# Down projections and the first output projection taken by rows of the weight, and its first unit placed inside attention

## The chip, the cores and the metric

One program runs on all 8 cores of a Trainium2 chip, in one launch. The metric is the device time of the slowest core in microseconds; lower is better. Each core computes its own 64 of 512 tokens, with 4 neighbours on each side (72 columns), and repeats what all need.

## The reference

```python
def hybrid_mixer(...):            # layer 0
    p = h @ w_in
    # gated DeltaNet in chunks, both directions, over context and latent tokens
    a_lat = dn_output(o_lat, gate, dn_norm)
    # 8 query heads over 2 key heads, q and k normed and rotated
    b_lat = blocked_attention(q_lat, k_all, v_all)
    return concatenate([a_lat, b_lat]) @ w_out

def short_conv_mixer(h, w_in, conv_w, w_out):   # layer 1
    gate_b, gate_c, xt = jnp.split(h @ w_in, 3, axis=-1)
    return (gate_b * dwconv(gate_c * xt, conv_w)) @ w_out

def conv_ffn(h, w_up, conv_w, w_down):          # both layers
    a, v = jnp.split(h @ w_up, 2, axis=-1)
    return (jax.nn.silu(dwconv(a, conv_w)) * v) @ w_down

# each layer:
    x = x + mod[2] * rms_norm(mixer(h), norm_mix_post)
    h = modulate(rms_norm(x, norm_ffn_pre), mod[3], mod[4])
    x = x + mod[5] * rms_norm(conv_ffn(h), norm_ffn_post)
```

The model width is 1024, the feed-forward's inner width 2816, the sequence 512 latent and 256 context tokens, everything float32. The six modulation vectors of a layer are products of `silu(c)` with `mod_w`.

## The kernel before

All tensors are kept turned, features on the partitions, 8 blocks of 128 (`KC`), tokens in the columns (`NQ` = 72). There is one instruction stream for each engine, written out by hand, with counting semaphores between them. SP issues all loads, in one fixed list; each waits until its place is free.

**First part, to about 388 us.** Input projections, the DeltaNet's triangular inverses (an elimination by VectorE, L1631 and L1634, on blocks gathered by ScalarE at L1245 and transposed at L1619) and a scan of six steps over pairs of chunks. Ten modulation vectors are computed meanwhile from 80 blocks of `mod_w` of 512 KB. The first 40 go through `mod_load` (L433), ScalarE and GpSimd, which adds them up in two buffers `mod_acc` at 34K and 42K of the working region; TensorE turns each sum into a column in `mod_columns` (L571), five vectors in all (`MOD_EARLY`). The other 40 (`MOD_PE` on) go through `pe_load` (L447) into seven places `pe_blk` and through TensorE (`mod_block`, L561). Blocks 40 to 44 are consumed ahead of 45 to 47, which stand straight before the turned products that lead to the scan; the rest lie inside the scan's steps. Places 5 and 6 of `pe_blk` share slot 0 of the projection's weights, so SP's load of block 45 waits for the projection's tile 20. Behind block 46 SP loads the cosine and sine tables, and then block 47.

**Attention.** For each half r of the query heads: `att_scores(r)` on TensorE (L914), `largest` on VectorE (L1770), the maxima turned on TensorE, `row_max` (L1775), the row maxima spread over the partitions (`max_rows`, L933), `lowered` (L1781, L1786) subtracting them on VectorE, `exponentials` on ScalarE (L1323), and `att_out(r)` on TensorE (L950), first the sums, then the values. `att_scores(0)` stands in the scan's last step behind both `scores`; `att_scores(1)` behind the norms of the DeltaNet's output (`delta_out`, L1888 to L1895). The output projection follows `att_out(1)`.

**The weight stream, from about 431 us.** The remaining weights, 96 units, come through a ring of 17 places of 1 MiB (`unit`, L514): 4 of `w_out`, 22 and 16 of the first feed-forward's up and down projections, 12 and 4 of the short convolution's, 22 and 16 of the second feed-forward's. A load into a place waits until TensorE has used the unit 17 before it (`tile_b`). Units hold two column tiles of 128 outputs over all 8 feature blocks, 8 KB on each partition; a down unit holds half of one column tile, 11 of 22 blocks, 704 KB, 5.5 KB on each partition. Every product goes through `mm_halves`, whose two matmuls of 64 outputs are L531 and L532; a float32 matmul shows as two instructions in the trace, so a full unit has 64 matmuls and 64 weight loads, a down unit 44.

A feed-forward is `up_down`: 11 groups of two up units (gate and value), with the convolution on VectorE (L1458), SiLU on ScalarE, and the product into `mid`; then, behind all of them, 8 down tiles of two units each, in two alternating banks:

```python
for t in range(KC):
    ytile_free(j, t)
    for part in range(2):
        ...
    if t:
        square_sum(j, t - 1)
boundary(j)
```

After each tile ScalarE squares it (L1339) and scales it by the norm's weight (L1340); TensorE adds the squares up one tile later. `boundary(j)` adds the last, ScalarE takes the root (L1347), VectorE the reciprocal (`rstd_post`, L1917), the residual and the next norm follow, and with them the next stage's input `h_win`. There are four boundaries: after `w_out`, each feed-forward, and the short convolution's output.

Of the kernel before, what the change touches and what calls it, by code (L numbers as in the profile page):

```python
# [6 lines left out]
F32 = mybir.dt.float32  # L7
# [53 lines left out]
DOWN_K = FC // 2  # L61
B_WOUT = 0
B_UP0 = B_WOUT + D_MODEL // UW
B_DOWN0 = B_UP0 + 2 * D_FF // UW
B_SCIN = B_DOWN0 + 2 * KC
B_SCOUT = B_SCIN + 3 * D_MODEL // UW
B_UP1 = B_SCOUT + D_MODEL // UW
B_DOWN1 = B_UP1 + 2 * D_FF // UW
B_UNITS = B_DOWN1 + 2 * KC
# [12 lines left out]
def hybrid_trunk(nc, A, out):  # L82
    ctx = ExitStack()
    with ctx:
# [24 lines left out]
        warm = place("warm", 1)  # L109
# [12 lines left out]
        def region(name, cols, at, dt=F32):  # L122
# [38 lines left out]
                  enumerate([x_at + 4 * K, x_at + 8 * K, slot_at[2], slot_at[4], slot_at[4] + 4 * K, slot_at[0], slot_at[0] + 4 * K])]  # L161
# [9 lines left out]
        oT = view(place("oT", HEADS * NQ, F32, slot_at[1]), "p (h t) -> p h t", t=NQ)  # L171
# [30 lines left out]
        Vt = view(region("Vt", NT * P, 104), "p (n t) -> p n t", t=P)  # L202
# [6 lines left out]
                enumerate([slot_at[i] for i in (0, 2, 3, 4, 5)] + [R + K * a for a in (0, 8, 16, 24, 56, 64, 72, 80)]  # L209
                          + [slot_at[1]] + [R + K * a for a in (32, 40, 48)])]  # L210
# [146 lines left out]
        GROUPS_FFN, GROUPS_SC = FC // 2, KC // 2  # L357
# [16 lines left out]

        def scores_of(g):
            return PS[:, 2 * g * 512:(2 * g + 2) * 512].rearrange("p (b x) -> p b x", b=2)[:, :, 0:3 * 2 * NQ]

        def max_bank(g, n, o=0):
            return bank(5 if g else 7, n, 256 + o)

        IS_DOWN = [B_DOWN0 <= u < B_SCIN or u >= B_DOWN1 for u in range(B_UNITS)]

        def tiles_until(u, r=1):

            return sum(1 if d else 2 for d in IS_DOWN[:u]) + (1 if IS_DOWN[u] else r + 1)

# [12 lines left out]
        def ytile(t):  # L399

            return bank(4 + t % 2, NQ)

# [3 lines left out]
        def _(sp):  # L406
# [28 lines left out]
            def pe_load(i):  # L435
# [7 lines left out]
                elif i == MOD_PE + 5:  # L443
                    sp.wait_ge(sem("tile"), 2 * (U_SPLIT + 5))
# [1779 lines left out]
```

## Time and profile before

| what | value |
|---|---|
| time, median of 3 runs | 721.78 us (719.96 to 721.87) |
| profiled execution | 715.65 us |
| its span on core 0 | 712.9 us (all cores: 699.0 to 713.2) |
| TensorE busy on core 0 | 548.9 us, 8980 matmuls |
| VectorE, ScalarE, GpSimd busy | 303.5, 234.0, 146.7 us |
| DMA | 158.87 MB, mean 223 GB/s |
| granted TensorE clock, mean of the span | 0.888 on core 0 |

The profile is of one execution, and each time in the rows is counted from the start of its span. The busy times overlap; they don't add up to the span. Cores differ by up to 14 us, since each starts with its own windows and chunks.

### The profile page before, as it was taken

The numbers are of one execution on the slowest core, as the hardware profiler recorded it, in microseconds if no ns is written. First come the engines' busy times: TensorE is split into PE (matmuls) and PEld (weight loads), VectorE is DVE, ScalarE is ACT, GpSimd is POOL, SyncE is SP. The second block draws the span as 40 slices with busy tenths as digits, with TensorE's granted clock in tenths as the row PEclk, the third lists the DMA queues.
The fourth block names the chain that finished last, engine by engine and source line by source line (L and its number), as shares of the span: only waits on it lengthen the run. The fifth ranks groups of instructions, "written<-read, shape, count | busy, mean of one in ns | idle before, by whom it ended". The sixth has DMA issues, their size and how long they took to land.

```text
span 712.9 us, 19878 instructions; the slowest of 8 cores (699.0 to 713.2 us)
## 1 busy us (share of the span) xinstructions
PE 548.9 (77%) x8980; PEld 490.8 (69%) x8980; DVE 303.5 (43%) x733; ACT 234.0 (33%) x496; POOL 146.7 (21%) x94
## 2 busy tenths in 40 slices
PE   1439969899965496898999967778776676687796
PEld 0117759898865375787888857778766675687786
DVE  0439445064489968975644462312200311222201
ACT  2315385885684661101112233211101210321112
POOL 1100034726643642135532200000000000000000
PEclk9968998699987786889999969889989899889999
DMA  8961736446618890043662599998999999788830
GB/s 241 337 203 45 198 127 207 119 177 196 233 60 311 250 314 30 1 136 125 215 237 85 194 321 335 331 352 312 294 322 341 342 341 323 286 266 278 279 131 19
DMA packets 30468, 158.87 MB, mean 223 GB/s; under 512 B 3760, under 2 KB 4528, under 8 KB 19504
## 3 DMA queue, kind: packets, MB, share of 16 engines
q1 hardware_dynamic: 30384, 157.61, 66.6%
q8 instruction: 70, 1.15, 0.7%
q14 instruction: 14, 0.11, 0.1%
HBM read 157.30 MB, written 0.29 MB: 221 GB/s over the span
## 4 chain that ended last, share of the span: by engine, by line
PE 55%; DVE 16%; issue 10%; DMA 8%; ACT 7%; SPq 3%; POOL 1%; DVEq 0%; POOLq 0%
PE ps L531 17%; PE ps L532 15%; DMA w_raw<-in_hyb 7%; DVE blocks_inv L1634 3%; DVE sub_prod L1631 3%; PE ps L561 3%; PE ps L820 2%; PE ps L675 2%; PE ps L843 2%; ACT blocks L1245 1%; PE ps L822 1%; PE ps L571 1%; PE ps L538 1%; PE ps L539 1%; PE ps L540 1%
## 5 line engine op out<-in xcount | busy, mean ns | idle before, releaser
L531 PE MATMUL ps<-h_win,ring 128*64 128x72 f32 x1792 | 133.0, 242 | 20.9 <-issue 14.9
L531 PEld LDWEIGHTS ps<-h_win,ring 128*64 128x64 f32 x1792 | 130.0, 152 | 23.6 <-issue 23.6
L532 PE MATMUL ps<-h_win,ring 128*64 128x72 f32 x1792 | 133.1, 242 | 16.4 <-issue 16.4
L532 PEld LDWEIGHTS ps<-h_win,ring 128*64 128x64 f32 x1792 | 129.9, 152 | 17.1 <-issue 17.1
L2003 POOL TENSOR_TENSOR mod_acc<-mod_acc,mod_blk 128x1024 f32<-128x1024 f32 x35 | 83.0, 2373 | 138.5 <-ACT mod_blk L1204 135.3
L532 PE MATMUL ps<-mid,ring 128*64 128x72 f32 x704 | 50.5, 234 | 11.8 <-issue 11.8
L532 PEld LDWEIGHTS ps<-mid,ring 128*64 128x64 f32 x704 | 48.8, 144 | 9.3 <-issue 9.3
L531 PEld LDWEIGHTS ps<-mid,ring 128*64 128x64 f32 x704 | 48.7, 144 | 7.3 <-issue 7.3
L531 PE MATMUL ps<-mid,ring 128*64 128x72 f32 x704 | 50.4, 234 | 3.8 <-issue 3.8
L1458 DVE SCALAR_TENSOR_TENSOR gate<-ps,vec,gate 128x71 f32<-128x71 f32 x88 | 21.6, 287 | 66.3 <-ACT gate L1368 65.5
L1204 ACT ACTIVATE mod_blk<-mod_blk,cvec 128x1024 f32<-128x1024 f32 x35 | 38.9, 1139 | 15.0 <-DMA mod_blk<-in_mod_w 15.0
L1917 DVE RECIPROCAL rstd_post<-rstd_post 128x72 f32<-128x72 f32 x4 | 2.4, 602 | 93.2 <-ACT rstd_post L1347 93.2
L1634 DVE TENSOR_TENSOR blocks_inv<-blocks_inv,sub_prod 128x31 f32<-128x31 f32 (+15 forms) x62 | 38.3, 618 | 2.1
L1368 ACT ACTIVATE gate<-ps,vec 128x72 f32<-128x72 f32 x44 | 11.7, 316 | 81.1 <-PE ps L532 81.1
L1339 ACT ACTIVATE squares<-ps 128x72 f32<-128x72 f32 x32 | 7.4, 230 | 93.2 <-PE ps L532 93.2
L1631 DVE TENSOR_TENSOR sub_prod<-blocks_inv,blocksT 128x31 f32<-128x31 f32 (+15 forms) x62 | 33.6, 542 | 0.9
L592 PE MATMUL ps<-mod_raw_a,cvec 128*32 128x512 f32 x64 | 13.1, 944 | 21.6 <-DMA mod_raw_a<-in_mod_w 21.6
L2023 POOL TENSOR_TENSOR dn_xt<-blocksT,const 128x512 f32<-128x512 f32 x12 | 18.3, 1533 | 52.7 <-DVE blocksT L1639 28.4
L675 PE MATMUL ps<-const,dn_small 128*128 128x128 f32 x176 | 25.9, 294 | 4.1 <-DVE S L1704 2.2
L531 PE MATMUL ps<-h_window,q_raw 128*64 128x72 f32 x192 | 16.9, 256 | 14.6 <-DMA q_raw<-in_hyb 10.4
L538 PE MATMUL ps<-h_hi,w_hi 128*128 128x512 f32 x64 | 26.5, 415 | 1.7 <-DVE conv_right L1474 1.7
L531 PEld LDWEIGHTS ps<-h_window,q_raw 128*64 128x64 f32 x192 | 15.6, 163 | 15.9 <-DMA q_raw<-in_hyb 10.7
(298 smaller groups left out, 1337.5 us busy)
## 6 DMA issues: line engine op xcount, KB each, us to landing
ring<-in_up SPq DMA_DIRECT2D x44, 1024.0 KB, 11.5
ring<-in_down SPq DMA_DIRECT2D x32, 704.0 KB, 6.0
mod_blk<-in_mod_w SPq DMA_DIRECT2D x40, 512.0 KB, 6.4
pe_blk<-in_mod_w SPq DMA_DIRECT2D x40, 512.0 KB, 6.1
ring<-in_sc_in SPq DMA_DIRECT2D x12, 1024.0 KB, 11.1
mod_raw_a<-in_mod_w SPq DMA_DIRECT2D x8, 1024.0 KB, 25.6
q_raw<-in_hyb SPq DMA_DIRECT2D x6, 1024.0 KB, 10.1
w_raw<-in_hyb SPq DMA_DIRECT2D x5, 1024.0 KB, 8.8
```

Source lines behind the costliest of these rows:

```text
L531: mm(dst[0:H64], w[:, 0:H64], x, start=start, stop=stop)
L532: return mm(dst[H64:P], w[:, H64:P], x, start=start, stop=stop)
L538: mm(dst, hi, xh[:, k, :], start=k == 0, stop=False)
L561: n = mm(mod_bank[B32 * j:B32 * (j + 1)], cvec[:, k, :], pe_blk[pe_place(i)][:, MW * j:MW * (j + 1)], start=k == 0, stop=k == KC - 1)
L675: i = mm(bank(b, P, h * P), smallv[:, 0, n, 4 * d + h:4 * d + h + 1].to_broadcast([P, P]), C(C_TRI + d), start=True, stop=True)
L820: i = mm(bank(4 + d, P, h * P), vT[:, h, chunk(k)], C(C_NEG), start=True, stop=k < 2)
L1204: nc.scalar.activation((mod_place(i) if k else mod_acc[q % 2])[:, :], mod_place(i)[:, :], ACT.Copy, scale=cvec[:, k, 0:1]).then_inc(sem("m ...
L1458: return V.scalar_tensor_tensor(out=dst, in0=src, scalar=w, in1=dst, op0=ALU.mult, op1=ALU.add)
L1631: V.tensor_tensor(p, x[:, 0:j + 1, j:j + 1].to_broadcast(shape), f[:, j, j + 1:B32].unsqueeze(1).to_broadcast(shape), ALU.mult).then_inc(s ...
L1634: V.tensor_tensor(x[:, 0:j + 1, j + 1:B32], x[:, 0:j + 1, j + 1:B32], p, ALU.subtract).then_inc(sem("elim"), 1)
L2003: G.tensor_tensor(mod_acc[q % 2][:, :], mod_acc[q % 2][:, :], mod_place(i)[:, :], ALU.add).then_inc(sem("mod_sum"), 1)
L2023: G.tensor_tensor(dst[:, :, :].rearrange("p h (q j) -> p h q j", j=B32), a, mask, ALU.mult).then_inc(sem("ex"), 1)
```

## The change

The down projections are cut by rows of the weight: 11 units a feed-forward, each two blocks of 128 rows by all 8 column tiles, 1 MiB. A unit belongs to one group of the up projection and is used behind the next group's up units, so down products run between up products, and all 8 tiles accumulate at once, five in bank 4 and three in bank 5, until the last unit. There are no products of ScalarE tile by tile: it squares five tiles and then three, VectorE scales the same (`weighted`), and all square sums stand at the boundary. The ring has 86 units in all.

`w_out` is cut the same way into four units: the one with the first attention rows comes first and is used between `max_rows(1)` and `att_out(1)`; two with the DeltaNet's rows and the one with the other attention rows follow `att_out(1)`.

For this, attention is moved forward: the values are turned ahead of the scan into banks 4 and 5, `att_scores(0)` stands ahead of the last step's first `scores`, its maxima between that step's operations on VectorE, `att_scores(1)` behind the step, `exponentials(0)` ahead of the output's squares, `attended(0)` ahead of `row_max(1)`, and `delta_out` behind `lowered(1)`. `oT` and `Vt` get other places.

In SP's list, windows 7, 9 and 10 of the query projection come before some of the modulation blocks that preceded them. Places 5 and 6 of `pe_blk` move to those of `mod_acc`, so block 45 waits until the five vectors' columns are done. The first unit of the ring is issued behind the tables and ahead of block 47, the second behind block 55.

```diff
-    enumerate([x_at + 4 * K, ..., slot_at[4] + 4 * K, slot_at[0], slot_at[0] + 4 * K])]
+    enumerate([x_at + 4 * K, ..., slot_at[4] + 4 * K, R + 34 * K, R + 42 * K])]
...
+        OUT_ROWS = [(HEADS, HEADS + 1), (0, 1), (2, 3), (HEADS + 2, HEADS + 3)]
+        def ydown(t):
+            return bank(4 + t // Y5, NQ, t % Y5 * NQ)
...
                 elif i == MOD_PE + 5:
-                    sp.wait_ge(sem("tile"), 2 * (U_SPLIT + 5))
+                    sp.wait_ge(sem("mod_done"), MOD_EARLY)
...
-            for u in range(U_SPLIT + 1, U_G):
+            for u in range(U_SPLIT + 1, U_G + 1):
                 window_unit(u)
-            for i in range(28, 34):
+            for i in range(28, 32):
                 mod_load(i)
-            for u in range(U_G, U_WOUT - 1):
-                window_unit(u)
-            for i in range(34, MOD_PE):
+            window_unit(U_G + 1)
+            for i in range(32, 34):
+                mod_load(i)
+            window_unit(U_AQ)
+            for i in range(34, 36):
                 mod_load(i)
             window_unit(U_WOUT - 1)
-            for i in range(MOD_PE, MOD_PE + 7):
+            for i in range(36, MOD_PE):
+                mod_load(i)
+            for i in range(MOD_PE, MOD_PE + len(pe_blk)):
                 pe_load(i)
...
                 if u == 0:
+                    sp.wait_ge(sem("tile"), 2 * (U_AQ + 1))
+                if u == 1:
+                    sp.wait_ge(sem("Z"), z_count(1, 0, 1))
+                if u == 2:
                     sp.wait_ge(sem("mod_used"), N_MOD - MOD_PE)
-                if u == 1:
+                if u == 4:
                     sp.wait_ge(sem("XF"), 2 * NT)
-                if u == 4:
+                if u == 5:
                     sp.wait_ge(sem("oe"), 2)
-                if u == 13:
+                if u == 14:
                     sp.wait_ge(sem("on"), 2 * HEADS)
-                if u == 14:
                     sp.wait_ge(sem("att_out"), 2)
...
-            for i in range(MOD_PE + 7, N_MOD):
+            unit(0)
+            for i in range(MOD_PE + len(pe_blk), MOD_PE + 2 * KC):
                 pe_load(i)
-            for u in range(B_UNITS):
+            unit(1)
+            for i in range(MOD_PE + 2 * KC, N_MOD):
+                pe_load(i)
+            for u in range(2, B_UNITS):
                 unit(u)
...
+            values_turned()
             for d in range(2):
                 keys_turned(d)
...
                 if not more:
-                    values_turned()
+                    att_scores(0)
                 scores(k)
...
+            pe.wait_ge(sem("att_out"), 1)
+            mixed_part(0)
             att_out(1)
+            for n in (1, 2):
+                pe.wait_ge(sem("on"), HEADS + 2 * n)
+                mixed_part(n)
+            pe.wait_ge(sem("att_out"), 2)
+            mixed_part(3)
...
+            def down_part(f, i, g0):
+                u = down_unit(f, i)
+                unit_in(u)
+                pe.wait_ge(sem("group"), g0 + i + 1)
+                for t in range(KC):
+                    for k in range(2):
+                        n = mm_halves(ydown(t), ring[u % RING][:, k * D_MODEL + t * P:k * D_MODEL + (t + 1) * P], mid[:, 2 * i + k, :],
+                                      start=t % Y5 == 0 and i == k == 0, stop=t in (Y5 - 1, KC - 1) and i == GROUPS_FFN - 1 and k == 1)
...
+            def up_down(f, g0):
                 for i in range(GROUPS_FFN):
                     bank_ready(g0 + i)
                     for part in range(2):
...
+                    if i == 1:
+                        ytile_free(2 * f + 1, 0)
+                    if i:
+                        down_part(f, i - 1, g0)
+                down_part(f, GROUPS_FFN - 1, g0)
+                boundary(2 * f + 1)
...
+            def squares(n):
+                for b in range(2):
+                    act.wait_ge(sem("down_bank"), 2 * n + b + 1)
+                    nc.scalar.activation(sq[:, half_tiles(b), :], ydown_half(b), ACT.Square).then_inc(sem("ysq"), 1)
...
+            def weighted(j):
+                for b in range(2):
+                    dve.wait_ge(sem("ysq"), y_count(j) + b + 1)
+                    V.tensor_tensor(yw[:, half_tiles(b), :], ydown_half(b), bc(post_w[:, j, half_tiles(b)], NQ), ALU.mult).then_inc(sem("yw"), 1)
```

## Rows read from the trace of the kernel before

**Rows 1.** The page's head, and its chain that ended last, by engine.
```profile
span 712.9 us, 19878 instructions; the slowest of 8 cores (699.0 to 713.2 us)
...
PE 55%; DVE 16%; issue 10%; DMA 8%; ACT 7%; SPq 3%; POOL 1%; DVEq 0%; POOLq 0%
```

**Rows 2.** Waits from 440 us on: engine, line, releaser: total us, times, longest.
```profile
PEld ps L531 <- issue: 32.7, 19, 3.2
...
PE ps L532 <- issue: 31.0, 16, 3.6
```

**Rows 3.** Stretches between TensorE's stops; last columns: granted clock, DMA share, GB/s.
```profile
576.90:604.90 28.00, 19.52 (x509) 18.98 (x509) 3.82 (x14) 2.22 (x8) 0.00 (x0) 0.88 0.99 332
583.90:590.90 7.00, 4.22 (x127) 4.07 (x128) 1.30 (x5) 0.89 (x3) 0.00 (x0) 0.95 0.99 339
656.30:676.80 20.50, 16.87 (x510) 16.28 (x510) 5.14 (x20) 3.42 (x12) 0.00 (x0) 1.00 0.87 277
688.00:692.00 4.00, 4.00 (x134) 4.00 (x131) 0.00 (x0) 0.44 (x2) 0.00 (x0) 1.00 0.01 4
```

**Rows 4.** The page's DMA queues: packets, MB, share of 16 engines.
```profile
q8 instruction: 70, 1.15, 0.7%
```

**Rows 5.** DMA packets from 562 to 612 us, then from 640 to 681 us.
```profile
DMA packets 2257, 16.55 MB, mean 331 GB/s; under 512 B 244, under 2 KB 244, under 8 KB 244
...
DMA packets 2257, 11.73 MB, mean 286 GB/s; under 512 B 251, under 2 KB 251, under 8 KB 2116
```

**Rows 6.** The ring's loads at L514: ns to issue, first and last start.
```profile
L514 SPq DMA_DIRECT2D ring<-in_down x32: 327/328/328, 466.8 to 680.1; - x32
```

**Rows 7.** SP's issues before the scan: start us, us.
```profile
235.22 4.98 SPq L447 DMA_DIRECT2D pe_blk<-in_mod_w  x7
...
255.63 6.30 SPq L447 DMA_DIRECT2D pe_blk<-in_mod_w  x8
```

**Rows 8.** The timeline before the scan, TensorE, ScalarE, VectorE: start us, us.
```profile
254.93 3.78 PE L561 MATMUL ps<-pe_blk,cvec 128*32 128x256 f32 x40
...
259.95 1.50 PE L561 MATMUL ps<-pe_blk,cvec 128*32 128x256 f32 x24
...
263.92 3.43 ACT L1245 ACTIVATE blocks<-dn_l 32x128 f32<-32x128 f32 x8
...
267.38 1.25 DVE L1619 STREAM_TRANSPOSE blocksT<-blocks 128x1024 f32<-128x1024 f32 x1 [4.35 <-ACT blocks L1245]
```

**Rows 9.** Stages of the weight stream; columns as in rows 3.
```profile
447.90:480.00 32.10, 25.47 (x615) 25.04 (x617) 7.90 (x39) 6.52 (x19) 0.00 (x0) 0.82 0.99 340
480.00:513.60 33.60, 28.09 (x797) 27.35 (x797) 7.70 (x30) 4.96 (x18) 0.00 (x0) 0.93 0.92 309
513.60:555.60 42.00, 27.45 (x737) 26.61 (x734) 0.30 (x1) 4.74 (x17) 0.00 (x0) 0.92 0.99 329
...
562.60:614.70 52.10, 38.82 (x1051) 38.03 (x1052) 7.43 (x29) 7.79 (x30) 0.00 (x0) 0.90 0.99 336
...
621.80:682.60 60.80, 50.06 (x1408) 48.92 (x1410) 14.82 (x59) 11.70 (x37) 0.00 (x0) 0.92 0.82 269
682.60:706.80 24.20, 23.15 (x738) 23.00 (x735) 0.30 (x1) 4.57 (x16) 0.00 (x0) 1.00 0.07 28
```

**Rows 10.** The chain that ended last, attention's end: start us, us, what.
```profile
400.30 1.67 PE ps L914 x24
...
406.56 0.45 DVE oT L1694
...
421.33 0.32 DVE max_part L1781
...
425.22 5.38 PE ps L950 x48
...
438.35 1.72 issue
...
442.54 0.61 DVE rstd_post L1917
```

More of the change, by code:

```diff
@@ L880, in _, with values_turned @@
             pe.wait_ge(sem("ev_a"), 2 * HEADS)
+            def values_turned():
+                pe.wait_ge(sem("M"), 2 * NT)
+                for n in range(NT):
+                    i = tr(bank(4 + n // 4, P, P * (n % 4)), av[:, n * P:(n + 1) * P], ident)
+                i.then_inc(sem("Vatr"), 1)
             for d in range(2):
@@ L973, in _ @@
                     mod_columns(len(MOD_VECS) - 1)
-                    att_scores(0)
+                    for g in range(A_KV):
+                        max_turned(0, g)
                 if more:
@@ L998, in _ @@
                     keys_turned(k + 3)
-            for g in range(A_KV):
-                max_rows(0, g)
+            att_scores(1)
             for h in range(HEADS):
@@ L1011, in _, with unit_in, mixed_part @@
                 max_rows(1, g)
-            att_out(1)
-            def unit_in(u):
-                pe.wait_ge(sem(f"load{u % RING}"), 16 * (EARLIER[u % RING] + u // RING + 1))
+            def unit_in(u):
+                n = ring_sem(u)
+                pe.wait_ge(sem(f"load{n}"), 16 * (EARLIER[n] + u // RING + 1))
+            def mixed_part(n):
+                unit_in(B_WOUT + n)
+                for t in range(KC):
+                    if n == 0 and t == Y5:
+                        pe.wait_ge(sem("ml"), 4)
+                    for k, c in enumerate(OUT_ROWS[n]):
+                        i = mm_halves(ydown(t), ring[(B_WOUT + n) % RING][:, k * D_MODEL + t * P:k * D_MODEL + (t + 1) * P], mix[:, c, :],
+                                      start=t % Y5 == 0 and n == k == 0, stop=t in (Y5 - 1, KC - 1) and n == 3 and k == 1)
+                    if n == 3 and t in (Y5 - 1, KC - 1):
+                        i.then_inc(sem("down_bank"), 1)
+                if n < 3:
+                    i.then_inc(sem("tile_b"), 1)
+            pe.wait_ge(sem("att_out"), 1)
+            mixed_part(0)
+            att_out(1)
+            for n in (1, 2):
[3 more added lines that the diff above has]
+            mixed_part(3)
             def wcol(u, k, r):
@@ L1323, in exponentials @@
                 nc.scalar.activation(p, p, ACT.Exp, scale=HD ** -0.5).then_inc(sem("expd"), 1)
+            for g in range(A_KV):
+                exponentials(0, g)
             act.wait_ge(sem("oe"), 2)
@@ L1807, in _ @@
                 intra(k)
+                if not more:
+                    for g in range(A_KV):
+                        largest(0, g)
                 eliminate_more(1)
@@ L1816, in _ @@
                 V.tensor_tensor(vnb[1][:, :, :], pbank(5), per(6, CHUNK_ORDER[1][s], 1), ALU.mult).then_inc(sem("vn1"), 1)
+                if not more:
+                    for g in range(A_KV):
+                        row_max(0, g)
                 intra(k + 1)
@@ L1826, in _ @@
                     rope(s - 1)
-                if not more:
-                    for g in range(A_KV):
-                        largest(0, g)
                 out_part(k)
@@ L1838, in _ @@
                     late_normed(6)
+                if not more:
+                    for g in range(A_KV):
+                        lowered(0, g)
                 out_part(k + 1)
```

177 lines of the change are left out of this document (91 added, 86 removed).

## The prediction

> **What bounds the kernel now.** I read the page first. Its head gives the span, 712.9 us on core 0, and the chain that ended last gives TensorE 55% and "issue" 10% [rows 1]: a tenth of the path is time in which an engine waited for nothing that the profile names. The change touches the last 300 us most, so I listed the waits from 440 us on. The largest that stand before TensorE's own instructions are again "issue", at L531 and L532, the two halves of every product of the streamed weights: 32.7 us before weight loads, 31.0 us before matmuls, up to 3.6 us each [rows 2]. No wait for a load of the ring is among them. So TensorE is not waiting for weights there, and yet it stops.
>
> Then I cut the stream into windows. A look at single stretches shows the period: 583.9 to 590.9 us holds 127 matmuls and 128 weight loads, 7.0 us, and the four such stretches from 576.9 to 604.9 take 28.0 us; from 656.3 to 676.8 four take 20.5 us; and 134 matmuls from 688 to 692, with the DMA engines idle, take 4.0 us [rows 3]. Between two stops lie 128 matmuls and 128 weight loads, 256 instructions. The instruction queue moved 70 packets, 1.15 MB, so 16.4 KB each [rows 4], 64 bytes for each of 256 instructions. The stop is the wait for the next block of instructions, and it is long when the DMA engines are full: 7.0 us a block at a share of 0.99, 5.1 us at 0.87, about 4.0 us at 0.01 [rows 3]. A unit of 1 MiB is 64 matmuls, half a block, so without stops it costs 2.08 us (128 matmuls at 688 to 692's spacing, with a little for its ends).
>
> What differs between the 7.0 and the 5.1? The share, and also what is in the queue. From 562 to 612 us units of 1 MiB are loading, 16.55 MB in 2257 packets, 244 of them under 8 KB. From 640 to 681 us units of 704 KB are loading, 11.73 MB in 2257 packets, 2116 of them under 8 KB [rows 5]. The down projection's units are 5.5 KB on each partition, all others 8 KB. The first was issued at 466.8 us, the last at 680.1 us [rows 6].
>
> **A, the loads before the scan.** The changed list has SP wait for the sums of the fifth modulation vector before the blocks 45 and 46, and puts the cosine and sine tables and the first unit of the ring ahead of block 47. Before, seven blocks were issued from 235.22 us, the tables behind them, and 47 at 255.63 us [rows 7]. TensorE finished the fifth vector's columns at 254.9, took what had landed, and reached the last block at 259.95 to 261.45 [rows 8]. Now 45 and 46 (0.5 MiB each), two tables (0.25 each), the unit (1) and 47 (0.5) follow that moment: 3.0 MiB. At 340 GB/s [rows 9] a MiB takes 3.08 us, so 9.2 us, and with 0.7 us to the first issue and about 1.5 us for the last to land (estimate: block 47, issued at 255.63, was in use by 259.95 to 261.45, so 0.5 MiB takes at most 5.8 us from issue to use, 1.5 of it transfer [rows 7, 8]) the last block is there at 266.3 and its products end at 266.7: +5.3. Behind it on TensorE stand the turned products and the norms' sums; behind those ScalarE's gathers (263.92 to 267.35) and VectorE's transpose at 267.38, after 4.35 us of waiting for them [rows 8]. The scan's elimination on VectorE starts from that transpose, so the delay goes through. Cover: none that I see; the values' turning and ScalarE's copy of it, moved in here, lie in the same wait and cost nothing. On SP the window loads, brought ahead of some modulation blocks, wait for nothing new; behind the new wait stand only the loads counted here, and behind unit 1's wait on the scan's start blocks 56 on, used far later. The earlier loads of window 9 and 10 give some cores back up to 2 us. I take +5.0; bounds 0 (the blocks come sooner than I count) and +6.
>
> **C, attention's end.** Before: last output added at 406.56 to 407.0, VectorE lowers, normalizes, and only then starts the second half's maxima; from its last maximum's copy (421.33) to the products of the second half (425.22) are 3.9 us, these take 5.4 us to 430.6, and all four units follow, with a stop of 1.72 us in them; the rstd stands at 442.54 [rows 10]. After: the first half's maxima and its lowering now lie between the last step's operations, so the outputs come later, by about 2 us (estimate: half of what the like of it takes in the second half, 3.9): 409.0. Scores 1.7 [rows 10]: 410.7. First attention product, same kind as the 5.4: 416.1. Turning and row maxima, about 1.3: 417.4. Lowering and exponentials 3.9: 421.3; the first unit, 2.1 us, lies in that. Second product 5.4: 426.7. Three units, 6.2: 432.9. One stop: 434.6. Squares, their sum, root: 1.4: 436.0. That is −6.5. What is left out is one unit, one wait for all eight norm products, and half of VectorE's queue. Bounds −3.5 (two stops of 3 us instead of one of 1.7) and −10 (the outputs not later, both products at full clock).
>
> **B, the stream.** The matmuls are the same: 16.5 blocks for each feed-forward. What changes is what loads beside them. All ring loads are now 8 KB on a partition.
> - First up projection, second half, 480 to 513.6: 797 matmuls, 6.2 blocks, 33.6 us, 5.40 each, with down units loading. The first half, with up units loading, took 32.1 us for 615, 4.8 blocks, 6.68 each [rows 9]. At 6.68: +8.0.
> - First down projection, 513.6 to 555.6: 737 matmuls, 5.76 blocks, 7.3 each, up-type units loading already [rows 9]. It loses the eight square sums among the products. At 7.0: −1.7.
> - Short convolution: 52.1 us for 8.2 blocks [rows 9], same loads, same order: 0.
> - Second feed-forward: before 60.8 + 24.2 = 85.0 us [rows 9]. The ring holds 17 units, so the last load is issued when the last 17 are still to be used. Of 33 units 16, eight blocks, run beside loads: at 6.84 (between 6.68 and 7.0) 54.7 us. The last 17 run alone: 8.5 x 4.16 = 35.4 us. Together 90.1: +5.1.
> Sum +11.4. Bounds: below, if the fetch wait follows the share and not the packets, 0; if in addition all blocks of the second feed-forward run at 5.4, −6; above, 7.0 in every block, f0 115.5 against 107.7 and f1 91.4 against 85.0 with nothing back: +14.
>
> The rows show a block of 128 matmuls at 7.0 us beside a full queue of 8 KB pieces, at 5.1 beside shorter ones and at 4.0 beside none [rows 3]. "DMA: Bandwidth & Descriptors" of the Trainium skill, section Queues, rings and completion order, says that each DMA engine turns from one queue to another only at whole packets; by that a fetch waits longer behind bulk pieces of 8 KB, which speaks against this change, and the trace agrees in sign; by that rule the sum stays as it is. "Runtime: NRT & Kernel Launch" of the Trainium skill, section Instruction fetch mechanics, says that the code comes in blocks of 16 KiB, 256 instructions, the next fetched while one runs. The trace agrees on the size, 16.4 KB a packet, not on the cover, 7.0 us against 4.0; by that rule B would be 0 and the total that of rival 2.
>
> **D, the boundaries.** ScalarE's 8 small squares and 8 scaled copies a stage become 2 squares there and 2 products on VectorE, all of them behind the last matmul of their half, and the eight square sums all stand at the boundary. The last square now covers three tiles where it covered one, and three square sums, not one, follow it. The trace has no square of three tiles; the whole of the end with one (the stop's end at 440.07 to the reciprocal at 442.54) is 2.5 us [rows 10], most of it the tile's own products. I take a tenth of that, 0.3 us, at each of three boundaries inside the stream: +0.9. Bounds 0 and +2.
>
> **Sum.** 5.0 − 6.5 + 11.4 + 0.9 = +10.8 on the profiled execution's span of 712.9 us (its time is 715.65, 6.1 under the median of the three timed runs). On the median, 721.8: 732.6.
>
> **Rivals.**
> 1. Faster. The fetch wait doesn't know packets: it follows the bytes that stand in the queue, and these are nearly the same (81.3 MiB issued from 407 to 680 before, 80 after), so B is 0; and A is covered by cores that were late for other reasons. Then −6.5 + 0.9: 716.2. For it: the share, too, differs between the fast and slow blocks (0.87 and 0.99), so packets and share aren't told apart by one pair. Against: 480 to 513.6 has a share of 0.92 and 5.40 us, close to the 0.99 of its neighbour at 6.68. It decides if blocks beside loads stay at 5.5 us or below where the share is under 0.95. Chance 0.20.
> 2. No change. B is 0 but A is paid: −0.6, so 721.2. It decides if neither up projection gets slower.
> The Trainium skill's rule that fetches are covered (above) comes out here as well. Chance 0.12.
> 3. More. Every block with loads beside it at 7.0, the tail only −3.5, A 5.3: 5.3 − 3.5 + 14.2 + 0.9 = +16.9, 738.7. For it: 7.3 a block in the first down stage. Chance 0.15.
> 4. The forecast, 0.53: its own range 726 to 737.
>
> **Numbers.** Slower by over 0.3% (2.2 us, about what a measurement of this kernel tells from no change): forecast and rival 3, 0.68. Within: 0.12. Faster: 0.20. The range, 717 to 741, leaves out 0.1 to 0.2 at rival 1 and the far end of rival 3.
>
> **What would show it.** Blocks of 127 or 128 matmuls at 6.7 to 7.0 us in both feed-forwards while the ring loads, and a DMA share over 0.9 up to about 690 us; last 17 units at about 2.1 us each; "issue" before L531 and L532 above the present sums, by some 12 us; a wait of TensorE on a modulation block just before the turned products, and the transpose some 5 us later; the first rstd of the stream 6 us earlier measured from the last output. I am wrong if up blocks stay at 5.4 us, if the transpose stays at 267, or if "issue" falls, for instance because interleaved down units leave holes in the queue.

## The result: 1.6% slower, as forecast

The changed kernel takes 732.46 us, the median of 4 runs (729.62 to 734.10); the kernel before, beside it on the same chip, 720.87 us (719.88 to 721.87). The ratio is 1.0163, 95% interval 1.0124 to 1.0202. The forecast was 732.6, slower. In some executions of either kernel one die shows a lower granted clock and the time is some per cent longer; the medians given for the experiments count these, the ratios leave them out.

That agreement is closer than the reasoning deserves, as the rest shows: the place of the loss was right, the term before the scan was 5.0 us where 7.0 were lost, and the mechanism that I gave for the largest term was wrong.

The page of the changed kernel, core 5, the slowest, its head and the chain that ended last; the profiled execution took 734.10 us:

```profile
span 732.2 us, 19838 instructions; the slowest of 8 cores (712.7 to 732.2 us)
...
PE 55%; DVE 14%; issue 10%; DMA 9%; ACT 7%; SPq 3%; POOL 1%; DVEq 0%; ACTq 0%; POOLq 0%
```

"issue" has the same tenth of the path as before [rows 1]. The waits from 440 us on, as in [rows 2]; the two halves of a product are now L579 and L580:

```profile
PEld ps L579 <- issue: 35.0, 17, 3.8
PE ps L579 <- issue: 32.7, 13, 3.6
...
PE ps L580 <- issue: 23.5, 15, 2.5
```

Before the matmuls of both halves these are 56.2 us. The same two rows before were 53.3: 31.0 at L532 [rows 2] and this one:

```profile
PE ps L531 <- issue: 22.3, 13, 2.8
```

So "issue" rose by 2.9 us, where the forecast had some 12. Nothing waits for a load of the ring here either. The stages, as in [rows 9] (columns: the stretch and its length, busy time and count of TensorE, its weight loads, VectorE, ScalarE and GpSimd, granted clock, DMA share, GB/s); core 5 runs 6 us behind the core 0 of [rows 9] at the first feed-forward and 19 at the end of the second:

```profile
453.40:569.50 116.10, 84.98 (x2116) 82.79 (x2118) 16.43 (x71) 13.61 (x40) 0.00 (x0) 0.81 0.99 336
569.50:577.10 7.60, 3.45 (x68) 3.02 (x64) 4.36 (x16) 2.77 (x9) 0.00 (x0) 0.67 0.70 291
577.10:629.20 52.10, 45.28 (x1050) 44.50 (x1052) 7.37 (x29) 7.73 (x30) 0.00 (x0) 0.73 0.89 298
629.20:636.40 7.20, 2.85 (x46) 2.35 (x42) 4.00 (x15) 2.88 (x10) 0.00 (x0) 0.61 0.65 196
636.40:689.40 53.00, 40.21 (x1089) 39.43 (x1091) 8.63 (x35) 7.37 (x22) 0.00 (x0) 0.90 0.87 292
689.40:725.80 36.40, 33.90 (x1032) 33.81 (x1027) 6.49 (x26) 6.24 (x18) 0.00 (x0) 0.95 0.13 43
...
475.30:516.00 40.70, 29.45 (x764) 28.62 (x764) 5.14 (x20) 3.42 (x12) 0.00 (x0) 0.84 1.00 336
516.00:569.00 53.00, 37.35 (x904) 36.42 (x905) 5.98 (x22) 5.38 (x15) 0.00 (x0) 0.77 0.99 336
```

The first feed-forward, 453.4 to 569.5, takes 116.1 us where the three rows of before sum to 107.7 [rows 9]. In the steady stretch from 475.3 to 516.0, six blocks, a block takes 6.8 us at a DMA share of 1.00; before, the second half of the up projection had blocks of 5.4 [rows 9]. From 516 to 569, where the granted clock is 0.77, 904 matmuls take 53.0 us, 7.5 a block. The short convolution has 52.1 us in both. The second feed-forward is 53.0 + 36.4 = 89.4 us against 85.0. The two inner boundaries take 7.6 and 7.2 us; before, from the ends of the stages in [rows 9], 7.0 and 7.1.

Before the scan, SP's issues, then TensorE's work on the last blocks of the modulation and VectorE's transpose, as in [rows 7] and [rows 8]:

```profile
236.72 16.94 SPq L481 DMA_DIRECT2D pe_blk<-in_mod_w  x7
253.71 0.42 SPq L531 DMA_DIRECT2D cosT<-in_cos  x1
254.17 0.96 SPq L532 DMA_DIRECT2D sinT<-in_sin  x1
255.17 1.49 SPq L558 DMA_DIRECT2D ring<-in_w_out  x1
256.70 3.28 SPq L481 DMA_DIRECT2D pe_blk<-in_mod_w  x5
...
251.98 3.75 PE L609 MATMUL ps<-pe_blk,cvec 128*32 128x256 f32 x40
...
260.95 1.08 PE L609 MATMUL ps<-pe_blk,cvec 128*32 128x256 f32 x8 [2.40 <-DMA pe_blk<-in_mod_w]
268.16 1.08 PE L609 MATMUL ps<-pe_blk,cvec 128*32 128x256 f32 x8 [6.12 <-DMA pe_blk<-in_mod_w]
...
276.46 1.25 DVE L1701 STREAM_TRANSPOSE blocksT<-blocks 128x1024 f32<-128x1024 f32 x1 [4.83 <-ACT blocks L1321]
```

The blocks' load stands from 236.72, over the new wait, to 253.71; the tables, the unit and block 47 follow. TensorE has the columns done at 251.98 and waits 2.40 us for block 46 and 6.12 us for block 47. Attention's end, from the chain, as in [rows 10]:

```profile
433.89 3.16 PE ps L1001 x48
442.68 2.99 issue
...
447.78 0.61 DVE rstd_post L2005
```

One core of one execution is a thin base, since cores differ by up to 20 us. The table has the means over the 8 cores of each profiled execution, in us, from the starts of the instructions in the traces; e3 to e12 are the experiments of the next section. "Columns to turned" runs from the end of the fifth vector's columns to the first turned product; "to scan" and "scan" go on from there to the last scan step's first residual, "to first root" from it to ScalarE's first root of the stream; the next three from root to root; "issue" sums TensorE's issue waits between first and last root.

| kernel | columns to turned | to scan | scan | to first root | feed-forward 0 | short conv. | feed-forward 1 | issue |
|---|---|---|---|---|---|---|---|---|
| before | 6.9 | 22.3 | 110.3 | 47.8 | 112.9 | 59.7 | 91.8 | 51.5 |
| changed | 13.9 | 22.6 | 111.9 | 41.9 | 123.2 | 57.9 | 96.8 | 54.4 |
| e3 loads put back | 9.4 | 22.2 | 111.6 | 41.7 | 124.0 | 56.9 | 97.1 | 54.1 |
| e4 old down units | 14.0 | 22.9 | 111.8 | 38.9 | 117.4 | 60.0 | 92.2 | 50.6 |
| e8 both | 9.1 | 21.9 | 111.5 | 40.7 | 115.6 | 59.8 | 92.0 | 53.6 |
| e11 before, padded | 7.4 | 22.2 | 112.0 | 47.6 | 121.3 | 61.8 | 101.8 | 69.5 |
| e12 paced | 8.8 | 22.0 | 111.8 | 40.0 | 146.7 | 81.3 | 167.3 | 14.0 |

From before to changed: +7.0, +0.3, +1.6, −5.9, +10.3, −1.8, +5.0, in sum +16.5 us. The profiled execution before, 715.65 us, is quicker than all timed runs of its kernel, and the changed one, 734.10, is the slowest of its four, so this sum is larger than the 11.6 us between the medians; the signs and the order of the terms are what it is good for. The granted clock differs too: over the three stages its means are 0.90, 0.86 and 0.95 before and 0.84, 0.81 and 0.88 in the changed kernel, so part of the +10.3 and +5.0 may be the clock's.

### The profile page after: what moved, and what is told of

Same layout as the page of the kernel before. It is cut to its first block, busy times and chain, and to the rows that moved or that the text cites. A ratio compares the mean times of both kernels' runs of the same rounds, so it can differ in the third digit from the quotient of the medians.

```text
span 732.2 us, 19838 instructions; the slowest of 8 cores (712.7 to 732.2 us)
## 1 busy us (share of the span) xinstructions
PE 568.3 (78%) x8980; PEld 509.2 (70%) x8980; DVE 305.7 (42%) x739; ACT 225.9 (31%) x454; POOL 146.2 (20%) x94
## 4 chain that ended last, share of the span: by engine, by line
PE 55%; DVE 14%; issue 10%; DMA 9%; ACT 7%; SPq 3%; POOL 1%; DVEq 0%; ACTq 0%; POOLq 0%
PE ps L579 18%; PE ps L580 15%; DMA w_raw<-in_hyb 7%; DVE sub_prod L1713 3%; DVE blocks_inv L1716 3%; PE ps L609 2%; PE ps L870 2%; PE ps L723 2%; PE ps L893 2%; DMA pe_blk<-in_mod_w 2%; ACT blocks L1321 1%; PE ps L872 1%; PE ps L619 1%; PE ps L586 1%; PE ps L587 1%
## 5 line engine op out<-in xcount | busy, mean ns | idle before, releaser
L579 PE MATMUL ps<-h_win,ring 128*64 128x72 f32 x1792 | 141.8, 249 | 23.3 <-issue 17.4
L580 PE MATMUL ps<-h_win,ring 128*64 128x72 f32 x1792 | 141.6, 249 | 15.5 <-issue 15.5
L579 PEld LDWEIGHTS ps<-h_win,ring 128*64 128x64 f32 x1792 | 137.6, 158 | 20.8 <-issue 20.8
L580 PEld LDWEIGHTS ps<-h_win,ring 128*64 128x64 f32 x1792 | 137.4, 158 | 20.9 <-issue 20.9
L579 PE MATMUL ps<-mid,ring 128*64 128x72 f32 x704 | 56.6, 245 | 10.0 <-issue 10.0
L580 PE MATMUL ps<-mid,ring 128*64 128x72 f32 x704 | 56.8, 246 | 8.0 <-issue 8.0
L580 PEld LDWEIGHTS ps<-mid,ring 128*64 128x64 f32 x704 | 53.6, 154 | 10.7 <-issue 10.7
L579 PEld LDWEIGHTS ps<-mid,ring 128*64 128x64 f32 x704 | 53.4, 154 | 8.5 <-issue 8.5
L1716 DVE TENSOR_TENSOR blocks_inv<-blocks_inv,sub_prod 128x31 f32<-128x31 f32 (+15 forms) x62 | 36.3, 585 | 2.1
L609 PE MATMUL ps<-pe_blk,cvec 128*32 128x256 f32 x320 | 23.7, 418 | 9.4 <-DMA pe_blk<-in_mod_w 9.4
L579 PE MATMUL ps<-h_window,q_raw 128*64 128x72 f32 x192 | 16.5, 251 | 15.6 <-DVE qT L1540 15.1
L723 PEld LDWEIGHTS ps<-const,dn_small 128*128 128x128 f32 x176 | 23.9, 210 | 5.2 <-DVE S L1786 2.4
L579 PEld LDWEIGHTS ps<-h_window,q_raw 128*64 128x64 f32 x192 | 15.0, 157 | 16.8 <-DVE qT L1540 15.4
```

The costliest lines, as they stand in the source:

```text
L579: mm(dst[0:H64], w[:, 0:H64], x, start=start, stop=stop)
L580: return mm(dst[H64:P], w[:, H64:P], x, start=start, stop=stop)
L609: n = mm(mod_bank[B32 * j:B32 * (j + 1)], cvec[:, k, :], pe_blk[pe_place(i)][:, MW * j:MW * (j + 1)], start=k == 0, stop=k == KC - 1)
L723: i = mm(bank(b, P, h * P), smallv[:, 0, n, 4 * d + h:4 * d + h + 1].to_broadcast([P, P]), C(C_TRI + d), start=True, stop=True)
L1716: V.tensor_tensor(x[:, 0:j + 1, j + 1:B32], x[:, 0:j + 1, j + 1:B32], p, ALU.subtract).then_inc(sem("elim"), 1)
```

## The experiments

Each was run beside the kernel before on its chip; ratios are to that. On the chip of e1 to e4 these kernels and the one before had like granted clocks (means of a run 0.85 to 0.89 and 0.86 to 0.88), so the clock does not explain the ratios there.

**e1, e2: pieces of 4 KB.** The forecast's largest term rested on the size of the pieces in the queue, 8 KB against 5.5. So the pieces were cut, in the changed kernel (e1) and in the one before (e2), with the same number of loads:

```diff
-   sp.dma_start(ring[u % RING][:, :], src).then_inc(...)
+   sp.dma_start(ring[u % RING][:, :].rearrange("p (k c) -> p k c", k=2), src.rearrange("k p c -> p k c")).then_inc(...)
```

> The changed kernel, with every load of the ring cut into two pieces of 4 KB on each partition where it was one of 8 KB; same bytes, same number of loads, same waits. Theory (a fetch of the next instruction block waits behind the bulk pieces, longer behind long ones): the blocks of 128 matmuls beside loads fall from 7.1 us to about 5.1 to 5.7, the sum of the issue waits in the stream falls by a third or more, and the time falls until the loads themselves bound it: 80 MiB at 3.1 us from 413 us on, and 43 us behind the last, about 705 us of span against 732, a ratio to the kernel before of about 0.975 to 0.985. Rival (the wait follows the DMA engines' busy share, whatever the size of the pieces): the share stays at 0.99, the blocks stay at 7.1 us, and the time stays within 0.5% of the changed kernel's 732.

> The kernel before, with its ring loads cut in two in the same way (8 KB into two of 4 KB, the down units' 5.5 KB into two of 2.75 KB). Theory: the stretches that took 7.0 us a block (first half of the first up projection, first down projection, short convolution) go to 5.1 to 5.7; about 20 such blocks, so 25 us, of which the loads' own rate gives back some: about 700 us, ratio 0.97. Rival (share alone): 721, ratio 1.00.

Measured: e1 732.32 us, ratio 1.0131 (1.0076 to 1.0186); e2 721.81, ratio 1.0013 (0.9984 to 1.0042). Nothing moved. The theory was wrong in both, and the wait for one fetch can be looked at by itself. In the changed kernel TensorE resumes at 489.8 us, on core 5; the next packet of the instruction queue starts at 494.65, takes 0.9 us, and TensorE resumes 1.5 us behind it, at 497.1, having stood for 2.4 us. What the DMA engines moved from resuming to that packet, and then the packet itself:

```profile
DMA packets 219, 1.61 MB, mean 331 GB/s; under 512 B 23, under 2 KB 23, under 8 KB 23
...
q8 instruction: 1, 0.02, 5.5%
```

The same stretch between a resumption and the fetch in e1:

```profile
DMA packets 397, 1.53 MB, mean 344 GB/s; under 512 B 23, under 2 KB 23, under 8 KB 397
```

And in the kernel before, beside the down units' loads:

```profile
DMA packets 150, 0.74 MB, mean 273 GB/s; under 512 B 19, under 2 KB 19, under 8 KB 150
```

4.9 us and 1.61 MB in 219 packets; 4.5 us and 1.53 MB in 397 packets; 2.7 us and 0.74 MB in 150 packets. Between the first two, nearly twice the packets for nearly the same bytes in nearly the same time: the length of a packet is not what a fetch waits for.

**e3: the loads before the scan put back.** Block 47 ahead of the tables and the first unit:

```diff
-            sp.dma_start(cosT[:, :], A["cos"])...
-            sp.dma_start(sinT[:, :], A["sin"])...
-            unit(0)
-            for i in range(MOD_PE + len(pe_blk), MOD_PE + 2 * KC):
+            pe_load(MOD_PE + len(pe_blk))
+            sp.dma_start(cosT[:, :], A["cos"])...
+            sp.dma_start(sinT[:, :], A["sin"])...
+            unit(0)
+            for i in range(MOD_PE + len(pe_blk) + 1, MOD_PE + 2 * KC):
```

> The changed kernel, with the two tables and the first unit of the ring issued behind modulation block 47, not ahead of it. Theory (the 1.5 MiB ahead of block 47 hold up the turned products before the scan, and all of it passes on): the first turned product comes 7 us after the fifth vector's columns, not 14, the scan starts 6 to 7 us earlier, and the time is 725 to 727. Rival (the new wait for the columns is what costs, the loads ahead of block 47 are nothing): at most 2 us earlier, 731. Second rival (the stream is bound by its own loads, so an earlier scan gives nothing): the scan earlier, the end not.

Measured: 727.65 us, ratio 1.0090 (1.0048 to 1.0133), against 1.0163 for the changed kernel; the two intervals just overlap, and e1, the changed kernel with other pieces on this chip, had 1.0131. The three loads ahead of block 47 cost 4.5 of the 7.0 us between columns and turned products (13.9 to 9.4 in the table); 2.5 stay. I put them down to the new wait, from what core 4 shows (no run was made without it); SP's issues and TensorE's blocks:

```profile
252.96 2.49 SPq L481 DMA_DIRECT2D pe_blk<-in_mod_w  x3
...
256.44 0.95 SPq L554 DMA_DIRECT2D ring<-in_w_out  x1
...
252.86 3.79 PE L609 MATMUL ps<-pe_blk,cvec 128*32 128x256 f32 x40
...
261.48 1.08 PE L609 MATMUL ps<-pe_blk,cvec 128*32 128x256 f32 x8 [2.97 <-DMA pe_blk<-in_mod_w]
263.52 1.08 PE L609 MATMUL ps<-pe_blk,cvec 128*32 128x256 f32 x8 [0.96 <-DMA pe_blk<-in_mod_w]
```

Blocks 45, 46 and 47 all leave at 252.96 or later, where 45 and 46 were long under way before [rows 7], and TensorE waits 2.97 us for 46 and 0.96 for 47.

**e4, e8: the old down units.** The changed kernel with the down projections as before, 704 KB, behind all up units (e4), and with the loads of e3 as well (e8). What is left of the change in e8 is the attention part, the first output projection by rows, the new wait and the reordered window loads. e4 puts back three things at once: the size of the down units, their place in the order, and the squares tile by tile; e11 takes the size by itself.

```diff
-                    if i:
-                        down_part(f, i - 1, g0)
-                down_part(f, GROUPS_FFN - 1, g0)
+                for t in range(KC):
+                    ytile_free(j, t)
+                    for part in range(2):
+                        u = (B_DOWN1 if f else B_DOWN0) + 2 * t + part
+                        ...
+                    if t:
+                        square_sum(j, t - 1)
```

> The changed kernel with the down projections of the kernel before: units of one column tile's half, 704 KB, behind all up units, squares and scaling tile by tile; the loads' order, the attention part and the first output projection by rows stay as changed. Theory (the down units' shape is what made the two feed-forwards 10.3 and 4.9 us longer): the span from the first rstd to the last returns to 264 us, the time to 719 to 721. Rival (the feed-forwards are longer because the ring's loads start and end otherwise, with the loads' order and the attention part): they stay at 278 us in sum, and the time at 731.

> The attention part and the first output projection alone: the changed kernel with the down projections of the kernel before, and with tables and first unit behind block 47. By the parts so far (the first output projection's rstd 5.9 us earlier after the last scan step, the loads' order then costing 1 to 3 us, the changed down units gone): 716 to 720, below the kernel before. Rival (what attention's part gives is taken back by the first feed-forward, whose loads were issued no earlier): 721 to 724.

Measured: e4 724.18 us, ratio 1.0045 (1.0012 to 1.0079); e8 714.92, ratio 0.9995 (0.9963 to 1.0026), where the kernel before took 716.29 on its chip. So the new down projections are worth 1.2% of the 1.6 (0.9 if e1 stands for the changed kernel on e4's chip), the three loads 0.5 to 0.7; each is a difference of two ratios that are known to 0.3 to 0.4%. The second feed-forward of e4, core 1, is that of before, 5.6 us a block and a DMA share of 0.81:

```profile
627.30:687.80 60.50, 48.59 (x1378) 47.27 (x1378) 13.84 (x56) 11.11 (x35) 0.00 (x0) 0.94 0.81 263
687.80:712.40 24.60, 23.21 (x741) 23.12 (x739) 1.01 (x5) 4.81 (x17) 0.00 (x0) 1.00 0.14 45
```

e8 isn't told from no change, so the rival has it by the ratio. In the table a gain of 7.1 us up to the first root is there (47.8 to 40.7), but 2.2 us before the scan, 1.2 in it and 2.7 in the first feed-forward take most of it back.

**e5, e6, e7: smaller loads, by partitions.** Down units had been smaller loads as well as smaller pieces. So each load was cut in two (e5) and four (e6), and in four in the kernel before (e7):

```diff
+   for part in range(0, P, P // 4):
+       sp.dma_start(ring[u % RING][part:part + P // 4, :], src[part:part + P // 4, :]).then_inc(...)
```

> The changed kernel, each ring load of 1 MiB issued as two loads of 512 KB, 64 partitions each, still 8 KB on a partition. Pieces of 4 KB changed nothing (wait before a fetch 4.4 us, block 6.9 us, as with 8 KB), and the down units' 704 KB had waits of 3.2 us. Theory, new (a fetch waits until the load that the DMA engines are at, and the next, are through; what counts is the size of one load, not of its pieces: 4.4 us for 1 MiB, 3.0 for 704 KB): the wait falls to about 2.2 us, the block to 5.0, the issue waits of the first feed-forward from 32 to about 20 us, and the time to 705 to 718, where the loads' own rate begins to bound it. Rival (the wait follows the busy share or the bytes that stand in the queue): same wait, same 731.

> As the last, in four loads of 256 KB, 32 partitions each. Theory (size of one load): the wait about 1.1 us, blocks of 4.3 to 4.5 us where the weights are there; then the weights are late, TensorE waits for loads of the ring for the first time, and the stream takes 80 MiB at 3.1 us plus 43: about 705. Rival (share or bytes in the queue): same wait, same 731.

> The kernel before, its ring loads in four parts of 32 partitions. Theory: as the last, 81.3 MiB at 3.1 us from 407 us on, then the last 16 small units, 33 us: about 692 of span, 700 us of time, ratio 0.97. Rival: 721.

Measured: e5 829.92 us (814.78 to 832.24), with 716.29 beside it, and no ratio; e6 831.35, ratio 1.1616 (1.1561 to 1.1672); e7 818.94, ratio 1.1456 (1.1391 to 1.1520). A miss of a kind that neither theory had: loads that cover a part of the partitions are slow. One wait for a fetch in e6, core 0:

```profile
DMA packets 261, 1.40 MB, mean 226 GB/s; under 512 B 90, under 2 KB 90, under 8 KB 90
```

226 GB/s with the engines fully busy, where the changed kernel has 331. The wait grew to 6.2 us, but the bytes are again 1.4 MB. That is the finding: wait times rate stays. Why the rate fell is open.

**e9, e10: smaller loads, all partitions.** The clean form of the last: two loads of 4 KB a partition, and four of 2 KB.

```diff
+   cols = src.shape[1] // 2
+   for part in range(2):
+       sp.dma_start(ring[u % RING][:, part * cols:(part + 1) * cols], src[:, part * cols:(part + 1) * cols]).then_inc(...)
```

> The changed kernel, each ring load of 1 MiB as two loads of all 128 partitions with 4 KB on each. So far the wait of an instruction fetch times the rate of the loads is the same number of bytes, about 1.45 MB: 4.4 us at 335 GB/s with pieces of 8 KB or of 4 KB in one load, 6.1 to 6.4 us at 230 GB/s with loads of 64 or 32 partitions. Only the down units, 5.5 KB a partition, had less: 3.0 us, 1.0 MB. Theory (what stands ahead of a fetch is a fixed number of partition rows of a load, 11 or 12 on each DMA engine, whatever their length): the wait halves to 2.2 us, blocks of 4.8 to 5.2 us, time 705 to 715. Rival (a fixed number of bytes stands ahead of it while the queue is full, and the down units' blocks were quicker because the queue had holes): wait 4.4 us, time 732.

> As the last, four loads of 2 KB a partition. Theory (rows): wait about 1.1 us, no more stops, TensorE waits for the ring's loads; 705. Rival (bytes): wait 4.4 us, 732, or more if loads of 2 KB rows are slower.

Measured: e9 735.17 us, ratio 1.0231 (1.0128 to 1.0333); e10 732.51, ratio 1.0209 (1.0111 to 1.0307). Both came out as the rival had it. One wait in e9, core 4, 5.2 us:

```profile
DMA packets 464, 1.70 MB, mean 326 GB/s; under 512 B 50, under 2 KB 50, under 8 KB 464
```

Over all waits in the streams of the 8 cores, medians, from the packets' records; "full" is a busy share of the engines above 0.97 during the wait:

| kernel | load, piece | wait for the fetch | moved meanwhile | waits |
|---|---|---|---|---|
| before, full | mixed | 4.40 us | 1.52 MB | 137 |
| before, share 0.80 to 0.97 | mostly 704 KB, 5.5 KB | 2.8 us | 0.8 MB | 76 |
| changed, share 0.80 to 0.97 | 1 MiB, 8 KB | 4.5 us | 1.4 MB | 42 |
| changed, full | 1 MiB, 8 KB | 4.50 us | 1.51 MB | 178 |
| e1, full | 1 MiB, 4 KB | 4.44 us | 1.48 MB | 202 |
| e9, full | 512 KB, 4 KB | 4.19 us | 1.45 MB | 188 |
| e10, full | 256 KB, 2 KB | 4.18 us | 1.37 MB | 183 |
| e6, full | 256 KB, 32 partitions | 6.36 us | 1.43 MB | 277 |
| e11, full | 1 MiB, 8 KB | 4.44 us | 1.50 MB | 218 |

Beside a full queue a fetch waits while 1.4 to 1.5 MB of loads go by, whatever the loads look like. The busy share alone does not set the wait: at 0.80 to 0.97 it was 2.8 us before and 4.5 in the changed kernel. What stands in the queue does, as the same traces show. For each wait, the bytes that had been issued and not yet moved when TensorE resumed, and the median wait (counted from 430 us on):

| standing in the queue | before | e11, described below |
|---|---|---|
| under 0.3 MB | 1.4 us (10 waits) | 1.1 us (8) |
| 0.3 to 0.8 MB | 2.3 us (48) | none |
| 0.8 to 1.2 MB | 2.8 us (48) | 3.0 us (22) |
| 1.2 to 1.6 MB | 4.0 us (35) | 4.1 us (62) |
| 1.6 to 2.5 MB | 4.5 us (54) | 4.7 us (72) |
| over 2.5 MB | 4.5 us (64) | 4.5 us (101) |

The wait grows with the queue up to some 1.5 MB and no further. Under 1.2 MB stood there in 106 of 259 waits before and in 28 of 235 in the changed kernel. Two things follow. With nothing loading a wait is still 1.1 to 1.2 us in the median, so of the 4.5 us some 3.4 are the loads', 1.1 MB at 335 GB/s; in e6 it is 5.3 of 6.4 us, 1.2 MB at 226. And a block beside a full queue takes the wait, 1.0 us for the packet and 1.4 more to resume, some 6.8 us in the kernel before, of which a slower clock fills more with work: the sum of the issue waits can stay while blocks grow longer.

**e11: the old order, filled up.** If that is so, the blocks beside the old down units were quick because each freed place asked for 704 KB where it had held 1 MiB, and the queue ran low between them. The kernel before, with those loads filled up to 1 MiB by bytes that nothing reads:

```diff
-        a[f"down{f}"] = units(inp["ffn_w_down"][f], DOWN_K, P)
+        down = units(inp["ffn_w_down"][f], DOWN_K, P)
+        a[f"down{f}"] = np.concatenate([down, down[:, :, 0:KC * UW - DOWN_K * P]], 2)
```

> The kernel before, in its own order, but each down unit loaded as 1 MiB, its 5.5 KB a partition filled up to 8 KB with more of the same weights, which nothing reads: 10 MiB more to load, not one instruction more. Theory (what makes blocks cost 7.0 or 5.2 us is how much each freed place asks the DMA engines for, so how full they are, and not whether down products stand between up products): the second half of the first up projection goes from 5.4 to 6.7 to 7.0 us a block, +8 to +10; the second feed-forward's 8.5 blocks beside down loads go to 7.0, +15, its last 16 units stay at 24 us; 740 to 747. Rival (the order of down and up products is what made the changed feed-forwards slower): about 721.

Measured: 736.53 us, ratio 1.0240 (1.0105 to 1.0375). The first feed-forward is 8.4 us longer than before, the second 10.0 (15 expected), with not one instruction moved. It loads 10 MiB more, but TensorE never waits for the ring; its issue waits grow from 51.5 to 69.5 us. On core 2 a stretch of the second up projection, and one of the first:

```profile
640.00:690.00 50.00, 37.29 (x1009) 36.26 (x1007) 10.27 (x40) 8.13 (x25) 0.00 (x0) 0.91 0.94 316
484.00:517.00 33.00, 21.33 (x611) 20.74 (x613) 6.42 (x25) 4.28 (x15) 0.00 (x0) 0.95 0.99 338
```

50.0 us for 1009 matmuls is 6.3 a block at a share of 0.94, where before had 5.5 at 0.82 [rows 9]; in the first 33.0 us for 611, 6.9 a block, where it had 5.4. That alone makes blocks slow; the interleaving of down and up products isn't needed for it. Whether the interleaving adds anything of its own was not tried.

**e12: loads paced.** The reverse: e8, with each half of a unit issued only when the same half of the unit before has landed, so that 0.5 to 1 MiB stands with the engines.

```diff
+                sp.wait_ge(sem(f"load{n}"), 16 * (EARLIER[n] + (u - 1) // RING + 1))
                 sp.dma_start(ring[u % RING][:, 0:cols], src[:, 0:cols])...
+                sp.wait_ge(sem("load_b"), 16 * u)
+                sp.dma_start(ring[u % RING][:, cols:2 * cols], src[:, cols:2 * cols])...
```

> The attention part alone (as e8), with the ring's loads issued in halves of 512 KB (352 KB for the down units), and each half only when the same half of the unit before has landed, so that between 0.5 and 1 MiB stands with the DMA engines, never several units. Theory (a fetch waits behind the bytes that stand in the queue: 1.45 MB of loads move in a wait of 4.4 us beside a full queue, 0.8 MB in one of 2.6 us where the queue has holes): waits of 1.5 to 3 us, blocks of 4.5 to 5.5 us, issue waits in the stream down from 54 us to under 30; then the weights come late or the loads' rate falls, since each half waits for a landing: 705 to 715, ratio 0.98 to 0.99. Rival (the wait does not depend on what stands in the queue but on the bytes moved near it, so on the rate alone): waits stay at 4 us or more while the engines are 90% busy, 715 or more.

Measured: 849.72 us, ratio 1.1747 (1.1692 to 1.1802). The waits of TensorE on core 5, the stretch from 500 to 550 us, and the packets from 500 to 560:

```profile
PE ps L582 <- DMA ring<-in_up: 56.2, 28, 4.1
...
PE ps L582 <- issue: 7.6, 6, 2.0
...
500.00:550.00 50.00, 27.80 (x656) 26.38 (x656) 3.85 (x15) 3.90 (x15) 0.00 (x0) 0.90 0.69 207
...
DMA packets 4200, 12.24 MB, mean 204 GB/s; under 512 B 465, under 2 KB 465, under 8 KB 4192
```

Issue waits fell from 53.6 to 14.0 us (table), as the theory had it, but this does not show that fetches came sooner: 656 matmuls in 50.0 us are 9.8 us a block, longer than the 6.8 of a fetch beside a full queue, so even a slow fetch would lie within it. The engines were 0.7 busy in the mean, not 0.9, so the rival's condition did not arise either. The price was mis-sized: 204 GB/s, not 340, so TensorE waits for the ring instead. This pacing left too little in the queue for the loads.

## Why the prediction was right, and where it was not

**The bound, right.** TensorE stands for instruction fetches, not for data; no run but the paced one waited for the ring.

**A, the place right, the size short.** +5.0 was the term and +6 its bound; columns to turned products grew by 7.0, and another 0.3 and 1.6 lie between there and the scan's end. I counted 9.2 us of transfer and some 2 of delay; on core 5 block 47 came into use 16.2 us after the columns (251.98 to 268.16). The four cores whose columns end last (251.6 to 254.3 us) had the longest way from there to the turned products, 13.9 to 17.1 us against 11.8 to 13.5. e3 splits it: 4.5 for the three loads, 2.5 that stay, which I put down to the wait. I had named only their sum. What the 1.6 us in the scan are was not tried.

**C, right in its sum.** −6.5 forecast, −5.9 measured (47.8 to 41.9), and −7.1 in e8. On core 5 the second product took 3.2 us, not 5.4, and the stop 3.0, not 1.7, so two of its terms missed in opposite directions.

**B, right in place and sign, wrong in mechanism.** The step that failed is the one on what differs between 7.0 and 5.1 us, with the last paragraph of part B: that a fetch waits longer behind pieces of 8 KB than behind 5.5. By e1, e2, e9 and e10 it does not. In its place: it waits for what stands in the queue, up to about 1.5 MB, and the old down units left less there. Rival 1 had that mechanism and drew the wrong price from it, B = 0, since I counted the bytes of the whole stream, nearly the same, and not those in the queue at each stop. The profile had a hint of the better reading: the share of 0.87 beside the 5.1 us, which I set beside the packet size and did not separate. The forecast number survived because both theories multiply the same blocks by the same measured 7.0 us. "DMA: Bandwidth & Descriptors" of the Trainium skill, section Queues, rings and completion order, with its turn at whole packets, was read as speaking against this change; with half the piece the wait stayed at 4.4 us (e1), so this case does not bear that reading out, and the measurement decides.

**B's size.** +11.4 forecast: 6.3 and 5.1 for the feed-forwards; +10.3 and +5.0 measured, the short convolution −1.8 where I had 0, at a DMA share of 0.88 for 0.99 (means over the cores); why was not tried. The first was short because its second half went to 7.5 us a block, not 7.0. Half of the 10.3 is issue waits (26.8 to 32.2 us, the mean over the cores), the other half TensorE's own time, at a granted clock of 0.81 in that stage on core 5. In the second they rose by only 0.8 of the 5.0 us (12.5 to 13.3), and the clock fell from 0.95 to 0.88. How much of this is the clock isn't separated: e2, whose units are those of before, took 96.4 us there at 0.83, the kernel before 91.8 at 0.95, and e9, with units of 1 MiB, 94.9 at 0.93. On core 5 the 8.5 blocks beside loads took 53.0 us, 6.2 each and not 6.84, and the last 16 units 36.4 us with the DMA share at 0.13, where 35.4 were worked out for 17. The two misses cancel in the stage's 89.4 us for 90.1. The "issue" sum missed its mark: +2.9 us over the three stages, for some 12.

**D.** +0.3 each forecast, +0.6 and +0.1 on the cores shown: too small to judge.

**The sum.** Against the medians, +10.8 forecast and +11.6 measured. Against the table, whose terms add up to 16.5, the forecast was short, by 4 in A with the scan and by 2 in B. The hit is in part luck.

## What to carry to other kernels

When an engine stands at "issue" every 128 matmuls with full DMA engines, price a change by what it asks of the queue at those moments: equal bytes in sum can still mean a fuller queue. A smaller load into each freed place can be worth more than a uniform one. And before a cause is taken from two rows that differ in two things, vary one: cutting the pieces was a small change and would have ruled one of them out.

## What the runs showed of the hardware that I had not expected

- A fetch beside full DMA engines waits while 1.4 to 1.5 MB go by, from loads of 256 KB to 1 MiB and pieces of 2 to 8 KB. With less in the queue it waits less, down to some 1.1 us with nothing loading.
- Loads of 32 or 64 partitions ran at 226 to 232 GB/s with the engines fully busy, loads of 128 partitions at 331 to 336 with the same pieces of 8 KB; e6 and e7 took some 14% longer than the kernels that they were made from.
- Waiting for a landing before the next 352 or 512 KB brought the rate to 204 GB/s.
